# One table of u and v rows: gathers of 8 KB in place of two of 4 KB, and earlier choices

## The chip, the cores and the metric

The kernel runs on all 8 NeuronCores of one Trainium2 chip. Each core computes 64 of the 512 tokens and keeps every weight and table in its own inputs; the cores do not exchange data. The metric is the device time of the slowest core in microseconds, the median of several executions: 452.25 us before the change (3 runs, 452.19 to 452.88). Lower is better.

## The reference, cut to what matters

The layer is a hybrid attention block followed by a product-key expert layer (PEER). Only the second part is touched by the change. All of it is float32.

```python
# D_MODEL 1024, 512 tokens, 8 heads, 128 keys per half, 128*128 = 16384 experts, top 16
q = (ht @ w_pq).reshape(T, 8, 2, 128)
s = einsum('thpd,pnd->thpn', q, sub_keys)            # 128 scores per head and half
sv, si = top_k(s, 16)
cand = sv[..., 0, :, None] + sv[..., 1, None, :]     # 16 x 16 sums
top_s, top_pos = top_k(cand.reshape(T, 8, 256), 16)
ids = take_along_axis(cand_id, top_pos)              # 16 experts per head and token
g = softmax(top_s)
a = gelu(einsum('chkd,cd->chk', peer_u[ids], h))     # one row of u per expert
y = einsum('chk,chkd->cd', g * a, peer_v[ids])       # one row of v per expert
x = x + gt2 * rmsnorm(y, g_post_ffn)
```

Each token needs 8 x 16 = 128 rows of `peer_u` and 128 rows of `peer_v`, each of 1024 floats (4 KB).

## The kernel before, in words

A core's first 200 us are the modulation, the projections, the attention and the output projection, with the weights streamed in rows of 8 and 16 KB. Then comes the expert layer. A partition stands for one token and one head of a pair of heads, so 128 partitions hold 64 tokens x 2 heads, and four pairs of heads (`PAIRS = 4`) follow one another. A "pick" `n` (0 to 63) is one chosen expert per partition; picks 16j to 16j+15 belong to head pair `j`.

For each head pair `j`:

- `queries(j)` (L1219, TensorE): 32 float32 matmuls, seen as 64 in the trace, of the weights `w_pq[j]` with `h2`. The first pair's queries are built another way, from rows (L1207, L1211). ScalarE copies the result (`query_copy`, L602).
- `score_keys(j)` (L1227, TensorE): the queries with the keys, into PSUM bank 4. Before the change it waits until the choice before has read the bank.
- `choose(j)` (VectorE): `level1` (L919 to L935) takes the top 16 of each half, `level2` (L943 to L971) the top 16 of the 256 sums and the ids, `normed_gates` (L977, L978) the softmax, with an exponential on ScalarE (`gates`, L607).

Picks are worked on in groups, `GROUPS = [4] * 14 + [2, 2, 2, 1, 1]`. For each group VectorE computes the dot products of the u rows with `h2` (`expert_dots`, L989), ScalarE the gelu (L631), and VectorE the weights (L997) and a diagonal per pick (L1001, four groups of diagonals deep). TensorE multiplies the v rows by the diagonals into banks 0 and 1 (L1263, 4 matmul records per pick) and so sums over all picks; this frees the pick's v place (`v_used`). The dot product frees the u place (`u_used`).

GpSimd issues the gathers, in order and in one queue: `gather_u(n)` (L444) into 8 places, and `gather_v` (L450) into 10 places, two picks behind u (`V_LAG = 2`). Each is an indirect DMA with one row index per partition: 128 rows of 4 KB. It waits for the ids of its head pair and for a free place, and whatever stands behind it on GpSimd waits too.

The order of the work is written out by hand. Before: VectorE runs `choose(0)`, then the groups, with `choose(1)`, `choose(2)` and `choose(3)` after groups 1, 4 and 8 (`CHOICES`). TensorE runs `queries(1)`, `score_keys(1)`, two small products (L1242, L1247) and `queries(2)`, then the groups, with `score_keys(2)` and `queries(3)` ahead of group 2 and `score_keys(3)` ahead of group 6 (`SCORED`). ScalarE copies the queries of pairs 2 and 3 after the gelu of groups 0 and 5 (`QUERIED`). The query weights of pairs 0 to 3 are loaded after the attention, into memory that other weights held.

After the last product, VectorE and ScalarE normalise, multiply and add (L1019 to L1030), and two DMAs store 128 KB each.

Of the kernel before, what the change touches and what calls it, by code (L numbers as in the profile page):

```python
# [26 lines left out]
P = 128  # L27
# [19 lines left out]
V_LAG = 2  # L47
DIAGS = 4
CHOICES = {1: 1, 4: 2, 8: 3}
QUERIED = {0: 2, 5: 3}  # L50
SCORED = {2: 2, 6: 3}
# [7 lines left out]
A_SLOTS, W_SLOTS, SPLIT_SLOTS, U_SLOTS, V_SLOTS, SQ_SLOTS = 3, 3, 2, 8, 10, 4  # L59
# [57 lines left out]
def build_layer(nc, xt_in, xo_in, vecs, lams, b_f, rel_bias, table, mask_in, own_block_in, w_fl, keys,  # L117
                w_ada, w_v, w_kq, w_o, w_pq, peer_u, peer_v, out):
# [8 lines left out]
    with ExitStack() as ctx:  # L127
# [36 lines left out]
        ctx.enter_context(nc.sbuf_tensor("held_ht", [P, 2 * KD * T], F32))  # L164
# [6 lines left out]
        v_rows = sb("v_rows", [P, V_SLOTS, D])  # L171
# [6 lines left out]
        u_rows = sb("u_rows", [P, U_SLOTS, D])  # L178
# [9 lines left out]
        ctx.enter_context(nc.sbuf_tensor("held_ada", [P, A_SLOTS * 2 * D + TT * D], F32))  # L188
        w_pq_sb = [*w_pq01, w_pq2, w_pq3]

# [52 lines left out]
        ids = sb("ids", [P, PICKS], U32)  # L243
        neg_best = sb("neg_best", [P, 2])
# [20 lines left out]
        vec_loaded, wfl_loaded, keys_loaded = sem("vec_loaded"), sem("wfl_loaded"), sem("keys_loaded")  # L265
# [3 lines left out]
        xo_loaded, lam_loaded = sem("xo_loaded"), sem("lam_loaded")  # L269
# [6 lines left out]
        u_loaded = [sem(f"u_loaded{i}") for i in range(U_SLOTS)]  # L276
        v_loaded = [sem(f"v_loaded{i}") for i in range(V_SLOTS)]
# [18 lines left out]
        x1_ready, x1_sq_ready, x1_sum_mm, x1_inv, x1_rstd = (sem(n) for n in ("x1_ready", "x1_sq_ready", "x1_sum_mm", "x1_inv", "x1_rstd"))  # L296
        h2_ready, h2_twice, h2_rows, x1_rows_mm, x1_rows_out = (sem(n) for n in ("h2_ready", "h2_twice", "h2_rows", "x1_rows_mm", "x1_rows_out"))
        shift_ready, shift_mm, shift_out = sem("shift_ready"), sem("shift_mm"), sem("shift_out")
        x1_scaled, x1_col_mm, x1_col_inv, x1_col_rstd = (sem(n) for n in ("x1_scaled", "x1_col_mm", "x1_col_inv", "x1_col_rstd"))
# [57 lines left out]
        def _(pool):  # L357
# [78 lines left out]
            def gather_u(n):  # L436
# [5 lines left out]
                if n >= U_SLOTS:  # L442
                    pool.wait_ge(u_used, n - U_SLOTS + 1)
                pool.indirect_dma_start(u_rows[:, n % U_SLOTS, :], None, peer_u,  # L444
                                        bass.IndirectOffsetOnAxis(ap=ids[:, n:n + 1], axis=0)).then_inc(u_loaded[n % U_SLOTS], 16)

            def gather_v(n):
                if n >= V_SLOTS:
                    pool.wait_ge(v_used, n - V_SLOTS + 1)
                pool.indirect_dma_start(v_rows[:, n % V_SLOTS, :], None, peer_v,  # L450
                                        bass.IndirectOffsetOnAxis(ap=ids[:, n:n + 1], axis=0)).then_inc(v_loaded[n % V_SLOTS], 16)

            for n in range(PICKS):
                gather_u(n)
                if n >= V_LAG:
                    gather_v(n - V_LAG)
            for n in range(PICKS - V_LAG, PICKS):
                gather_v(n)

        @block.scalar  # L460
        def _(act):
# [16 lines left out]
            act.dma_start(xo[:, :, :], xo_in).then_inc(xo_loaded, 16)  # L478
            act.dma_start(keys_sb[:, :, :], keys).then_inc(keys_loaded, 16)
# [147 lines left out]
            done.then_inc(gate2_ready, 1)  # L627
            for g, size in enumerate(GROUPS):
# [23 lines left out]
        def _(dve):  # L652
# [234 lines left out]
            dve.wait_ge(xo_loaded, 16)  # L887
# [7 lines left out]
            dve.wait_ge(x1_col_mm, 1)  # L895
            mean_and_inverse(rstd_col[:, 0:1], ps[0:OWN, 1, OWN:OWN + 1], D).then_inc(x1_col_inv, 1)

            dve.wait_ge(x1_sum_mm, 1)
            mean_and_inverse(rstd[:, 1, :], ps[:, 0, 0:OWN], D).then_inc(x1_inv, 1)
            dve.wait_ge(x1_scaled, 1)  # L900
            dve.wait_ge(x1_rstd, 1)
# [4 lines left out]
            dve.wait_ge(x1_col_rstd, 1)  # L906
# [7 lines left out]
            def level1(j):  # L914

                s = lambda p: ps[:, 4, p * P:(p + 1) * P]
# [42 lines left out]
            def decode(j, a, b):  # L959
# [12 lines left out]
                                       ALU.mult, ALU.add).then_inc(ids_ready, 1)  # L972

# [30 lines left out]
            choose(0)  # L1004

# [28 lines left out]
        def _(pe):  # L1034
# [187 lines left out]
            def score_keys(j):  # L1222
                pe.wait_ge(query_out, j + 1)
                if j >= 1:
                    pe.wait_ge(level1_done, j)
# [102 lines left out]
```

## Time and profile before

| | |
|---|---|
| time, median of 3 runs | 452.25 us (452.19 to 452.88) |
| span of the profiled execution, slowest of 8 cores | 446.1 us (cores from 428.5 to 446.1 us) |
| the profiled execution's own time | not recorded beside the span |
| busy: TensorE, VectorE, GpSimd, ScalarE | 336.1, 261.7, 156.9, 98.7 us |
| moved by DMA | 123.39 MB, of it 90.55 MB in GpSimd's queue |

The span runs from the first to the last instruction of a core. "Granted clock" is the share of full TensorE clock. The DMA share is the mean busy share of the core's 16 DMA engines.

### The profile page before, as it was taken

The numbers are of one execution on the slowest core, as the hardware profiler recorded it, in microseconds if no ns is written. First come the engines' busy times: TensorE is split into PE (matmuls) and PEld (weight loads), VectorE is DVE, ScalarE is ACT, GpSimd is POOL, SyncE is SP. The second block draws the span as 40 slices with busy tenths as digits, with TensorE's granted clock in tenths as the row PEclk, the third lists the DMA queues.
The fourth block names the chain that finished last, engine by engine and source line by source line (L and its number), as shares of the span: only waits on it lengthen the run. The fifth ranks groups of instructions, "written<-read, shape, count | busy, mean of one in ns | idle before, by whom it ended". The sixth has DMA issues, their size and how long they took to land.

```text
span 446.1 us, 3955 instructions; the slowest of 8 cores (428.5 to 446.1 us)
## 1 busy us (share of the span) xinstructions
PE 336.1 (75%) x1372; PEld 202.8 (45%) x1372; DVE 261.7 (59%) x591; ACT 98.7 (22%) x193; POOL 156.9 (35%) x186
## 2 busy tenths in 40 slices
PE   3437996999999999998700996899575719845874
PEld 1215884878888888836600735432121203211211
DVE  2599675358767897164620599853343497334462
ACT  4334452443233353021200310200000110000012
POOL 2076011001032000000674067177477337477400
PEclk9998999999999999998955999599789869969998
DMA  7995999988889748950599779399999989999951
GB/s 177 319 309 172 284 338 323 318 317 289 294 281 328 249 167 286 338 222 0 165 317 324 278 221 386 149 284 336 331 338 324 388 284 317 308 327 350 361 235 26
DMA packets 27364, 123.39 MB, mean 277 GB/s; under 512 B 3566, under 2 KB 3822, under 8 KB 21840
## 3 DMA queue, kind: packets, MB, share of 16 engines
q0 software_dynamic: 22288, 90.55, 60.6%
q1 hardware_dynamic: 4400, 31.90, 21.6%
q10 hardware_dynamic: 656, 0.69, 0.7%
q8 instruction: 11, 0.18, 0.2%
q14 instruction: 9, 0.07, 0.1%
HBM read 122.84 MB, written 0.29 MB: 276 GB/s over the span
## 4 chain that ended last, share of the span: by engine, by line
PE 43%; DMA 20%; issue 13%; DVE 11%; POOL 10%; another core or an unknown queue 1%; ACT 1%; SPq 0%; DVEq 0%; POOLq 0%
DMA u_rows<-in_peer_u,ids 8%; PE ps L1219 5%; POOL v_rows L450 5%; PE ps L1263 5%; POOL u_rows L444 5%; DMA a_raw<-in_w_ada 5%; PE ps L1039 4%; DMA v_rows<-in_peer_v,ids 4%; PE ps L1040 4%; PE ps L1041 4%; DVE a_raw L694 3%; PE ps L1137 3%; PE ps L1085 3%; DMA xt<-in_xt_in 3%; PE ps L1105 2%
## 5 line engine op out<-in xcount | busy, mean ns | idle before, releaser
L1263 PE MATMUL ps<-v_rows,diag 128*64 128x512 f32 x256 | 126.5, 651 | 42.4 <-DVE diag L1001 23.2
L989 DVE CUSTOM_DVE_ANT_0 u_rows<-u_rows,ps 128x1024 f32<-128x1024 f32 x64 | 76.7, 1219 | 70.9 <-DMA u_rows<-in_peer_u,ids 37.3
L1263 PEld LDWEIGHTS ps<-v_rows,diag 128*64 128x64 f32 x256 | 36.7, 150 | 130.0 <-issue 99.7
L444 POOL DMA_INDIRECT u_rows<-in_peer_u,ids x64 | 60.6, 947 | 84.3 <-DVE ids L971 49.2
L450 POOL DMA_INDIRECT v_rows<-in_peer_v,ids x64 | 60.8, 951 | 52.6 <-PE ps L1263 26.5
L694 DVE CUSTOM_DVE_ANT_0 a_raw<-a_raw,silu_row 128x1024 f32<-128x1024 f32 x48 | 60.2, 1285 | 10.4 <-DMA a_raw<-in_w_ada 10.4
L400 POOL DMA_DIRECT2D a_raw<-in_w_ada x16 | 8.8, 549 | 101.7 <-DVE mod_sum L694 101.7
L1039 PE MATMUL ps<-w_hi,ht_hi 128*128 128x512 f32 x64 | 27.5, 429 | 15.1 <-DVE ht_lo L723 7.6
L631 ACT ACTIVATE act_sb<-dots 128x4 f32<-128x4 f32 (+2 forms) x19 | 3.9, 205 | 146.1 <-issue 81.8
L718 DVE TENSOR_TENSOR w_lo<-w_raw,w_hi 128x1024 fp32r<-128x1024 f32 x16 | 20.7, 1296 | 18.3 <-ACT w_hi L496 18.3
L1219 PE MATMUL ps<-h,w_pq 128*128 128x64 f32 x192 | 24.2, 285 | 5.2 <-issue 5.2
L1040 PE MATMUL ps<-w_lo,ht_hi 128*128 128x512 f32 x64 | 26.8, 419 | 0.0
L1219 PEld LDWEIGHTS ps<-h,w_pq 128*128 128x128 f32 x192 | 23.8, 204 | 6.6 <-issue 6.6
L1041 PE MATMUL ps<-w_hi,ht_lo 128*128 128x512 f32 x64 | 26.5, 415 | 0.0
L1039 PE MATMUL ps<-ht_hi,w_hi 128*128 128x512 f32 x64 | 26.0, 406 | 0.0
L1041 PE MATMUL ps<-ht_hi,w_lo 128*128 128x512 f32 x64 | 25.0, 391 | 0.0
L1040 PE MATMUL ps<-ht_lo,w_hi 128*128 128x512 f32 x64 | 25.0, 390 | 0.0
L1039 PEld LDWEIGHTS ps<-w_hi,ht_hi 128*128 128x128 f32 x64 | 13.2, 206 | 19.3 <-DVE w_lo L718 8.7
L1247 PE MATMUL ps<-product,ones 128*64 128x512 f32 x4 | 3.3, 986 | 23.7 <-issue 23.7
L496 ACT ACTIVATE w_hi<-w_raw 128x1024 fp32r<-128x1024 f32 x16 | 16.8, 1053 | 13.1 <-PE ps L1041 13.0
L997 DVE TENSOR_TENSOR weight<-gate,act_sb 128x4 f32<-128x4 f32 (+2 forms) x19 | 3.1, 164 | 25.5 <-ACT act_sb L631 23.0
L1085 PE MATMUL ps<-h_own,w_raw 128*128 128x64 f32 x128 | 15.4, 273 | 0.0
(230 smaller groups left out, 447.5 us busy)
## 6 DMA issues: line engine op xcount, KB each, us to landing
a_raw<-in_w_ada POOLq DMA_DIRECT2D x16, 1024.0 KB, 7.3
a_raw<-in_w_ada SPq DMA_DIRECT2D x8, 1024.0 KB, 15.6
w_raw<-in_w_kq SPq DMA_DIRECT2D x8, 1024.0 KB, 10.6
w_pq<-in_w_pq SPq DMA_DIRECT2D x4, 2048.0 KB, 13.4
wo_sb<-in_w_o POOLq DMA_DIRECT2D x4, 1024.0 KB, 16.0
w_raw<-in_w_v SPq DMA_DIRECT2D x3, 1024.0 KB, 20.7
xt<-in_xt_in SPq DMA_DIRECT2D x4, 576.0 KB, 9.0
w_raw<-in_w_v SPq DMA_DIRECT2D x2, 512.0 KB, 15.4
```

Source lines behind the costliest of these rows:

```text
L444: pool.indirect_dma_start(u_rows[:, n % U_SLOTS, :], None, peer_u, bass.IndirectOffsetOnAxis(ap=ids[:, n:n + 1], axis=0)).then_inc(u_loade ...
L450: pool.indirect_dma_start(v_rows[:, n % V_SLOTS, :], None, peer_v, bass.IndirectOffsetOnAxis(ap=ids[:, n:n + 1], axis=0)).then_inc(v_loade ...
L496: act.activation(w_hi[:, s % SPLIT_SLOTS, :], w_raw[:, w % W_SLOTS, half * D:(half + 1) * D], ACT.Copy).then_inc(hi_done, 1)
L694: V.tensor_tensor_reduce(tile, tile, silu_row[:, :], 1.0, 0.0, ALU.mult, ALU.add, mod_sum[:, at // KD, at % KD:at % KD + 1]).then_inc(ada_ ...
L718: V.tensor_tensor(w_lo[:, s % SPLIT_SLOTS, :], w_raw[:, w % W_SLOTS, half * D:(half + 1) * D], w_hi[:, s % SPLIT_SLOTS, :].bitcast(F32), A ...
L989: V.tensor_tensor_reduce(u_rows[:, slot, :], u_rows[:, slot, :], ps[:, 5:7, :].rearrange("p a n -> p (a n)"), 1.0, 0.0, ALU.mult, ALU.add, ...
L1039: mm(dst, l_hi, r_hi, start=start, stop=False)
L1040: mm(dst, l_hi, r_lo, start=False, stop=False)
L1041: return mm(dst, l_lo, r_hi, start=False, stop=stop)
L1085: done = mm(ps[:, 2, 0:OWN], w_raw[:, w % W_SLOTS, D + k * P:D + (k + 1) * P], h_own[:, k, :], start=(k == 0), stop=(k == KD - 1))
L1219: done = mm(ps[:, 2, c * OWN:(c + 1) * OWN], w_pq_sb[j][:, k, c, :], h2[:, k, 0, :], start=(k == 0), stop=(k == KD - 1))
L1263: done = mm(ps[0:OWN, half, :], diag[:, g % DIAGS, e, :], v_rows[:, slot, half * HALF:(half + 1) * HALF], start=(n == 0), stop=(n == PICKS ...
```

## The change

The two tables become one, `peer_uv`, in which an expert's row of u and row of v lie side by side (2048 floats, 8 KB). One indirect DMA fetches both, into one of 18 places (`ROW_SLOTS = 18`), where u had 8 and v 10 places of half the size. Some of the places lie where query weights were: place 10 may be written once two query products are done, 14 once three are, 16 once all four are (`ROWS_AFTER`). A place is free again when its v row has been used. The last two picks (`TAIL = 2`) are fetched as single rows of 4 KB, both u rows and then both v rows, with indices that VectorE makes by a shift (`tail_ids`).

The choices move: `choose(1)` comes before the first group, `choose(2)` and `choose(3)` after groups 1 and 2. The scores go to banks 4, 0, 4, 3. TensorE does `score_keys(2)` and `queries(3)` before the first group and `score_keys(3)` ahead of group 1. A few semaphores are merged.

```diff
-V_LAG = 2
-CHOICES = {1: 1, 4: 2, 8: 3}
-QUERIED = {0: 2, 5: 3}
-SCORED = {2: 2, 6: 3}
+CHOICES = {1: 2, 2: 3}
+QUERIED = {0: 2, 1: 3}
+SCORED = {1: 3}
+KEY_BANKS = [4, 0, 4, 3]
-A_SLOTS, W_SLOTS, SPLIT_SLOTS, U_SLOTS, V_SLOTS, SQ_SLOTS = 3, 3, 2, 8, 10, 4
+A_SLOTS, W_SLOTS, SPLIT_SLOTS, SQ_SLOTS = 3, 3, 2, 4
+ROW_SLOTS, TAIL = 18, 2
+WHOLE = PICKS - TAIL
+ROWS_AFTER = {10: 2, 14: 3, 16: 4}
...
+            def slot_free(n):
+
+                if n in ROWS_AFTER:
+                    pool.wait_ge(query_mm, ROWS_AFTER[n])
+                if n >= ROW_SLOTS:
+                    pool.wait_ge(v_used, n - ROW_SLOTS + 1)
+
+            def gather_pair(n):
...
+                slot_free(n)
+                pool.indirect_dma_start(pair_row(n), None, peer_uv,
+                                        bass.IndirectOffsetOnAxis(ap=ids[:, n:n + 1], axis=0)).then_inc(rows_loaded[n % ROW_SLOTS], 16)
+
+            single_rows = peer_uv.rearrange("e (s d) -> (e s) d", s=2)
+
+            def gather_u(i):
+                slot_free(WHOLE + i)
+                pool.indirect_dma_start(u_row(WHOLE + i), None, single_rows,
+                                        bass.IndirectOffsetOnAxis(ap=tail_ids[:, 0, i:i + 1], axis=0)).then_inc(tail_u_loaded[i], 16)
...
+            for n in range(WHOLE):
+                gather_pair(n)
+            pool.wait_ge(ids_ready, TOPK // EARLY + PAIRS + 1)
+            for i in range(TAIL):
+                gather_u(i)
+            for i in range(TAIL):
+                gather_v(i)
...
             choose(0)
+            choose(1)
...
             queries(2)
+            score_keys(2)
+            queries(3)
...
                 if g in SCORED:
                     score_keys(SCORED[g])
-                    if SCORED[g] == 2:
-                        queries(3)
...
-        "peer_u": a["peer_u"][0],
-        "peer_v": a["peer_v"][0],
+        "peer_uv": np.concatenate([a["peer_u"][0], a["peer_v"][0]], axis=1),
```

## Rows read from the trace of the kernel before

**Rows 1.** Spans and mean granted TensorE clock of four cores.
```profile
core 1: 437.5 us, clock 0.897
core 2: 438.0 us, clock 0.922
...
core 5: 446.1 us, clock 0.907
...
core 7: 446.1 us, clock 0.866
```

**Rows 2.** Stretches of cores 0, 1, 4, 5, 7, 7: busy by engine, PEclk, DMA share, GB/s.
```profile
300.00:340.00 40.00, 26.58 (x53) 7.86 (x52) 19.95 (x56) 1.90 (x4) 23.82 (x26) 0.83 0.99 329
...
300.00:340.00 40.00, 28.49 (x56) 8.27 (x55) 18.66 (x53) 1.90 (x4) 25.08 (x27) 0.84 1.01 327
...
50.00:100.00 50.00, 50.00 (x241) 40.28 (x240) 32.07 (x60) 23.18 (x36) 5.43 (x10) 1.00 1.00 329
...
50.00:100.00 50.00, 45.56 (x203) 35.84 (x201) 26.83 (x47) 21.47 (x32) 3.80 (x7) 0.97 0.99 320
...
190.00:195.00 5.00, 4.62 (x12) 1.72 (x13) 4.51 (x8) 0.89 (x2) 0.00 (x0) 1.00 0.97 406
426.00:428.00 2.00, 1.67 (x5) 0.47 (x4) 0.75 (x3) 0.00 (x0) 0.00 (x0) 1.00 1.02 416
```

**Rows 3.** Stretches of core 7 around two pauses of the gathers, columns as before.
```profile
250.00:260.00 10.00, 10.00 (x30) 5.32 (x30) 5.86 (x33) 1.94 (x4) 2.85 (x3) 0.74 0.43 150
280.00:295.00 15.00, 15.00 (x50) 9.60 (x51) 11.68 (x45) 3.17 (x5) 3.73 (x4) 0.69 0.46 163
```

**Rows 4.** TensorE in time, core 1 then core 7: start, us, line, [idle before <-releaser].
```profile
223.61 7.36 PE L1219 MATMUL ps<-h,w_pq 128*128 128x64 f32 x64
...
247.12 0.27 PE L1219 MATMUL ps<-h,w_pq 128*128 128x64 f32 x1 [1.19 <-issue]
247.85 5.40 PE L1219 MATMUL ps<-h,w_pq 128*128 128x64 f32 x25 [0.46 <-issue]
253.18 14.96 PE L1263 MATMUL ps<-v_rows,diag 128*64 128x512 f32 x32
...
268.61 3.01 PE L1219 MATMUL ps<-h,w_pq 128*128 128x64 f32 x26
...
279.75 7.50 PE L1219 MATMUL ps<-h,w_pq 128*128 128x64 f32 x34 [1.20 <-issue]
```

**Rows 5.** GpSimd in time, core 1's first gather, then core 7's.
```profile
214.39 1.03 POOL L444 DMA_INDIRECT u_rows<-in_peer_u,ids  x1 [48.73 <-DVE ids L971]
...
214.22 1.03 POOL L444 DMA_INDIRECT u_rows<-in_peer_u,ids  x1 [48.73 <-DVE ids L971]
...
217.96 0.95 POOL L450 DMA_INDIRECT v_rows<-in_peer_v,ids  x1 [0.27 <-issue]
...
256.39 0.94 POOL L450 DMA_INDIRECT v_rows<-in_peer_v,ids  x1 [14.41 <-PE ps L1263]
...
290.46 0.94 POOL L450 DMA_INDIRECT v_rows<-in_peer_v,ids  x1 [13.95 <-PE ps L1263]
```

**Rows 6.** VectorE and TensorE in time at the end of core 1.
```profile
421.77 1.22 DVE L989 CUSTOM_DVE_ANT_0 u_rows<-u_rows,ps 128x1024 f32<-128x1024 f32 x1 [0.48 <-DMA u_rows<-in_peer_u,ids]
423.47 0.22 DVE L1001 TENSOR_TENSOR diag<-stacked,weight 128x64 f32<-128x64 f32 x1
424.30 1.22 DVE L989 CUSTOM_DVE_ANT_0 u_rows<-u_rows,ps 128x1024 f32<-128x1024 f32 x1 [0.61 <-DMA u_rows<-in_peer_u,ids]
425.53 5.36 PE L1263 MATMUL ps<-v_rows,diag 128*64 128x512 f32 x12 [0.47 <-DMA v_rows<-in_peer_v,ids]
```

**Rows 7.** VectorE in time on core 7, first instructions and ids of one choice.
```profile
254.33 0.49 DVE L919 MAX8 top_v<-ps 128x8 f32<-128x128 f32 x2
...
262.90 0.17 DVE L971 SCALAR_TENSOR_TENSOR ids<-picked 128x16 uint32<-128x16 f32 x1
```

More of the change, by code:

```diff
@@ L187, in build_layer, with pair_row, u_row, v_row @@
             w_pq3 = sb("w_pq3", [P, KD, 4, P], F32, s)
-        ctx.enter_context(nc.sbuf_tensor("held_ada", [P, A_SLOTS * 2 * D + TT * D], F32))
+        rows_ada = sb("rows_ada", [P, 5, 2 * D])
         w_pq_sb = [*w_pq01, w_pq2, w_pq3]
+        row_homes = [*((rows_wo, i) for i in range(4)), *((rows_w, i) for i in range(5)), (rows_ada, 2),
+                     *((rows_ht, i) for i in range(4)), *((rows_ada, i) for i in (0, 1, 3, 4))]
+        def pair_row(n):
+            home, i = row_homes[n % ROW_SLOTS]
+            return home[:, i, :]
+        def u_row(n):
+            return pair_row(n)[:, 0:D]
+        def v_row(n):
+            return pair_row(n)[:, D:]
         with ExitStack() as s:
@@ L275, in build_layer @@
         pq_loaded = [sem(f"pq_loaded{j}") for j in range(PAIRS)]
-        u_loaded = [sem(f"u_loaded{i}") for i in range(U_SLOTS)]
-        v_loaded = [sem(f"v_loaded{i}") for i in range(V_SLOTS)]
+        rows_loaded = [sem(f"rows_loaded{i}") for i in range(ROW_SLOTS)]
+        tail_u_loaded, tail_v_loaded = ([sem(f"tail_{x}_loaded{i}") for i in range(TAIL)] for x in "uv")
         pool_steps, act_steps, dve_steps = sem("pool_steps"), sem("act_steps"), sem("dve_steps")
@@ L441, in gather_u, with gather_v @@
                     pool.wait_ge(ids_ready, n // TOPK + TOPK // EARLY)
[L442 to L458, printed above, removed]
+                slot_free(n)
[6 more added lines that the diff above has]
+                                        bass.IndirectOffsetOnAxis(ap=tail_ids[:, 0, i:i + 1], axis=0)).then_inc(tail_u_loaded[i], 16)
+            def gather_v(i):
+                pool.indirect_dma_start(v_row(WHOLE + i), None, single_rows,
+                                        bass.IndirectOffsetOnAxis(ap=tail_ids[:, 1, i:i + 1], axis=0)).then_inc(tail_v_loaded[i], 16)
+            for n in range(WHOLE):
[5 more added lines that the diff above has]
+                gather_v(i)
         @block.scalar
@@ L627, in _ @@
             done.then_inc(gate2_ready, 1)
+            gates(1)
             for g, size in enumerate(GROUPS):
@@ L905, in _ @@
             dve.wait_ge(shift_out, 1)
[L906 removed]
+            dve.wait_ge(x1_rstd, 1)
             dve.wait_ge(rows_mm, 1)
@@ L972, in decode @@
                                        ALU.mult, ALU.add).then_inc(ids_ready, 1)
+                if j == PAIRS - 1:
+                    dve.wait_ge(ids_ready, TOPK // EARLY + PAIRS - 1)
+                    steps.count(V.tensor_scalar(tail_ids[:, 0, :], ids[:, WHOLE:], 1, None, ALU.logical_shift_left))
+                    V.tensor_scalar(tail_ids[:, 1, :], ids[:, WHOLE:], 1, 1, ALU.logical_shift_left, ALU.bitwise_or).then_inc(ids_ready, 2)
             def normed_gates(j):
@@ L1223, in score_keys @@
                 pe.wait_ge(query_out, j + 1)
-                if j >= 1:
-                    pe.wait_ge(level1_done, j)
+                if KEY_BANKS[j] in KEY_BANKS[:j]:
+                    pe.wait_ge(level1_done, j - 1)
+                if j == PAIRS - 1:
+                    pe.wait_ge(gate2_ready, 1)
                 for p in range(2):
-                    done = mm(ps[:, 4, p * P:(p + 1) * P], query[:, j % 2, p * P:(p + 1) * P], keys_sb[:, p, :], start=True, stop=True)
+                    done = mm(ps[:, KEY_BANKS[j], p * P:(p + 1) * P], query[:, j % 2, p * P:(p + 1) * P], keys_sb[:, p, :], start=True, stop=True)
                 done.then_inc(key_scores, 1)
-            pe.wait_ge(keys_loaded, 16)
+            pe.wait_ge(xo_keys_loaded, 32)
             pe.wait_ge(o_inv, 1)
```

58 lines of the change are left out of this document (31 added, 27 removed).

## The prediction

> **What bounds the kernel now.** I read the spans of the cores first, then the DMA share and rate by stretches, then TensorE in order of time, GpSimd's waits, and the end.
>
> The slowest cores, 5 and 7, have 446.1 us; core 1 has 437.5, core 2 has 438.0 [rows 1]. The profile gives no time of its own beside the span. The median of the runs shown is 452.25, so I take 452.25 - 446.1 = 6.1 us as what lies around the span, and assume that this execution is like the timed ones; a rival drops that.
>
> From about 214 us on the kernel gathers 64 rows of u and 64 of v for each of 128 partitions (64 tokens, each twice): 128 gathers of 128 x 4 KB, 67.1 MB. While they run, the DMA share is 0.99 to 1.01 and a core gets 327 to 329 GB/s [rows 2]. When the neighbour has finished (core 7 at 426 us), the same gathers run at 416 GB/s [rows 2]. So the stage is bound by a rate that two cores share, 329 + 327 = 656 GB/s, and not by GpSimd: an issue costs it 0.95 us and 0.27 us idle [rows 5], 2.44 us per pair, where 1.05 MB takes 1.05/0.328 = 3.2 us.
>
> On core 7 the DMA engines run dry twice [rows 3]: idle (1 - 0.43) x 10 + (1 - 0.46) x 15 = 5.7 + 8.1 = 13.8 us. The reader finds the cause in TensorE: the 64 matmuls of the third query product (head pair 2) take 7.36 us on core 1, but on core 7 single ones come with 1 to 3 us of idle time before them, and the products with v start only at 253.18. The fourth takes 268.61 to 287.25, 18.6 us [rows 4]. Until a product with v has run, no place of v comes free, so GpSimd waits 14.41 and 13.95 us [rows 5] with 18 gathers (9.4 MB, 28.8 us of DMA) as its whole lead. From its first gather to the end core 7 needs 446.1 - 214.2 = 231.9 us, core 1, whose queries run without gaps, 437.5 - 214.4 = 223.1 [rows 1, 5]. Stalls thus cost 8.8 us, 0.64 of the 13.8 us idle; the rest I lay to the shared rate, given by whichever core of the pair pauses.
>
> **The change part by part.** *One gather of 8 KB instead of two of 4 KB.* The bytes are the same. GpSimd issues 62 + 4 = 66 gathers instead of 128. If one with 8 KB rows costs what one with 4 KB costs (1.22 us; no row shows it) it is busy 62 us less; if twice that, nothing is saved. Both are under the 3.2 us of DMA per pair that hide them, so 0 us. The DMA rate: the queue in flight is made of 8 KB packets. Nearest row for rows of that length while both cores stream, 50 to 100 us: 329 + 320 = 649 GB/s at 0.99 [rows 2], 1.1% under 656, or +2.2 us on 67.1/0.328 = 204.6 us. On the other side, with the neighbour quiet, 16 KB rows ran at 406/0.97 = 419 and 4 KB rows at 416/1.02 = 408 [rows 2], 2.6% or -5.3 us. I take 0, nearest to the row in which both cores stream; both ends stay for the range.
>
> The Trainium skill (DMA: Bandwidth & Descriptors, "Why small descriptors are slow (HBM only)") puts a fixed three cycles of overhead on each packet. By that, 4096/32 + 3 = 131 beats become 128 + 1.5 per 4 KB, 1.1% or an estimated 2.3 us less. The trace shows such a gap only while the neighbour is quiet, so it is left out of the sum.
>
> *18 places of pairs.* Lead grows from 28.8 us to 18 x 3.2 = 57.6 us. But pair 14 waits for the third query product and pair 16 for the fourth, as their places hold those weights. Without stalls the fourth is done some 15 us after the second, near 240, and nothing runs dry. With core 7's stalls: 14 pairs are issued by 214.2 + 14 x 1.22 = 231.3, two more once the third queries are done, 253.2 as now; together 16.8 MB, DMA work until 216 + 51.2 = 267. Copy, scores and the fourth queries come next. At the duration of now (18.6 us) they end near 273; but in both stalls of now TensorE recovers some 5 us before the DMA runs dry: at 247.85 and 279.75, where the busy shares of the two stretches, less what follows GpSimd's restart at 256.39 and 290.46, put the dry spell's start near 253 and 284 [rows 3 to 5]. Here that is near 262, and the remaining queries at 7.4 us end at 269.5. I take that. DMA idle is then 269.5 - 267 = 2.5 us (bounds 0 and 6), at 0.64 an excess of 1.6 us (0 to 3.9) instead of 8.8: -7.2 us (-8.8 to -4.9). Afterwards TensorE takes 1.8 us per pair at full clock [rows 6] against 3.2 of DMA and works off 16 pairs that lie ready; the DMA is what is late next.
>
> *Choices earlier.* The second choice moves ahead of the first dot product, the third and fourth behind groups 1 and 2. One takes VectorE from 254.33 to 263.1, about 9 us [rows 7]. Queued behind it are dots, hence gelu, weights and diagonals, and then the freeing of places: covered by the 14 pairs in flight, 0 us. Were that cover gone, it would be 9 us each. Ids of all heads are there long before their gathers. The third head's gates move on ScalarE behind the first groups' gelu, hidden likewise. The fourth query product on TensorE, moved ahead of the first product with v, delay all products by 7.4 us (up to 18.6), covered as above.
>
> *Other banks for scores, merged semaphores, gate copy order.* One wait drops off, and the keys and own x share a semaphore long since raised: 0 us. Two shifts on VectorE for the last two ids are about 0.2 us each, by the row of ids [rows 7], under the gathers.
>
> *The end.* Now u runs ahead of v, so the diagonal of picks 60 and 61 waits before their v; after v of pick 61 come 12 matmuls in 5.36 us, ending at 430.9 on core 1. Gathers land 1.26 us apart (dots at 421.77 and 424.30, two gathers between) [rows 6]. Afterwards the order is pair 61, u62, u63, v62, v63. If v63 lands at 428 as now, pair 61 lands at 428 - 4 x 1.26 = 423.0. Its dot, gelu and diagonal take 421.77 to 423.69, 1.9 us [rows 6]. Four picks of 1.79 us then end at 432.1, that is +1.2 us (bounds 0 and 3).
>
> **Sum.** 446.1 - 7.2 + 1.2 = 440.1; with 6.1 around it 446.2 us. Core 2, which stalls little, would come to 438.0 + 1.2, so it does not overtake.
>
> **Rivals.** *A: the stage was never bound by the stalls in the timed runs.* For it: all four cores of one die, and none of the other, show the gaps, and the clock is lower there (0.866 on core 7, 0.922 on core 2) [rows 1]. Then the span behind 452.25 is core 2's 438.0, the shared rate is used up already, and the lead buys nothing: only the end is left, 452.25 + 1.2 - 0.5 (the few dry microseconds of core 2) = 453. Against it: the two slowest cores are both stalled ones, and three runs agree within 0.15%. 0.22.
>
> *B (slower): the wait for the fourth queries.* Pair 16 and all behind it on GpSimd hang on the last query product, which TensorE now has to bring while the queue is at its deepest. If the gaps last as long as the queue does, both products suffer in full. From the point where the fourth queries end after 267 + 13.8 = 281 us, more is idle than now. At 290 us it is 23 us, excess 14.7: 452.2 + 5.9 + 1.2 = 459. For it: the second stall, right behind the first; against it: TensorE recovered before the DMA ran dry in both. 0.12.
>
> *C: rows of 8 KB move faster*, with the forecast's other steps as they are: 446.2 - 5.3 = 441. For it the 419 against 408; against it the equal rate while both cores stream. 0.16.
>
> **How the numbers follow.** Forecast 0.50, A 0.22, B 0.12, C 0.16. Its own range is 446.2 with the idle bounds (-1.6, +2.3), the end (-1.2, +1.8) and the row rate (+2.2): 444 to 450. The range reaches down to C and up past A: 441 to 454, leaving out most of B and the tails. Taking 0.2% (0.9 us) as what can be told from no change: faster 0.66 (forecast and C), same 0.12 and slower 0.22 (A in two halves, B).
>
> **What would show it.** Right: the DMA share of the slowest core is at least 0.97 in all stretches from 220 us to its last 15 us, the gather stage needs 223 to 226 us from first gather to end, and the span is near 440. A: the span falls by under 2 us and the slowest core had no dry stretch. B: GpSimd waits over 10 us for TensorE at pair 16. C: the rate of a core is over 335 GB/s while its neighbour streams. The end is wrong if the last products start before the diagonal of 60 and 61 is what they wait for. The forecast is wrong if the stalls sit in the stretches with a full queue and still set the end.

## Result and profile after

The changed kernel takes 432.37 us (4 runs, 431.07 to 435.64), the kernel before on the same chip 452.22 us (4 runs, 451.53 to 452.88): a ratio of 0.962, 95% interval 0.951 to 0.974. The change is worth 19.9 us. The forecast was 446.2 us with a range of 441 to 454, so the direction was right and the size was not: the gain is more than three times the forecast 6 us, and the time lies below the range.

The time of a run is 1.7 to 1.9 us above the span of its slowest core (here 435.64 against 433.8). The median of before therefore stands for a span of about 450.4 us, and the profiled execution of before [rows 1] was one of its quicker ones. In 22 of 24 later runs of before, on four chips, the slowest core of one die had 437 to 444 us and that of the other 447 to 461 (in two both had over 449), so in most runs of before one die is slower, at a lower clock, and where it matters I set the quicker die beside the medians. In the four runs of the changed kernel the slowest cores of the two dies are at most 4.6 us apart.

The spans of the profiled execution after, which answer to [rows 1]:

```profile
core 0: 429.2 us, clock 0.879
core 1: 421.8 us, clock 0.885
...
core 4: 433.8 us, clock 0.856
```

Stretches of core 0 (two lines), core 1 (two) and core 4 (three) after, in the columns of [rows 2]:

```profile
300.00:340.00 40.00, 27.77 (x54) 8.04 (x53) 17.20 (x32) 0.62 (x3) 12.80 (x14) 0.87 1.00 332
340.00:380.00 40.00, 29.89 (x54) 8.28 (x52) 17.74 (x32) 0.62 (x3) 13.37 (x15) 0.83 0.98 341
...
300.00:340.00 40.00, 27.20 (x49) 7.79 (x50) 17.94 (x34) 0.83 (x4) 11.32 (x12) 0.83 0.99 332
340.00:380.00 40.00, 28.97 (x56) 8.37 (x57) 17.75 (x32) 0.62 (x3) 11.33 (x12) 0.87 0.99 340
...
245.00:260.00 15.00, 14.53 (x69) 14.34 (x69) 11.48 (x43) 0.68 (x3) 1.89 (x2) 0.50 1.00 345
340.00:380.00 40.00, 29.65 (x55) 8.55 (x54) 16.88 (x33) 0.61 (x3) 11.78 (x13) 0.82 0.99 335
...
266.00:272.00 6.00, 6.00 (x18) 3.61 (x18) 0.95 (x3) 3.10 (x5) 1.89 (x2) 0.50 0.85 269
```

A core gets 332 to 341 GB/s in these stretches where it got 327 and 329 while its neighbour streams [rows 2]; from 300 to 380 us as a whole it is 336 to 338 on each of the eight cores. The long dry stretches (time in which the DMA engines have nothing to do) are gone: where core 7 had shares of 0.43 and 0.46 [rows 3], core 4 has 1.00 from 245 to 260 us and loses (1 - 0.85) x 6 = 0.9 us from 266 to 272.

GpSimd of core 4 after, and then TensorE with the late line of ScalarE, in order of time; they answer to [rows 5] and [rows 4]:

```profile
215.73 1.03 POOL L466 DMA_INDIRECT rows_wo<-in_peer_uv,ids  x1 [48.99 <-DVE ids L1000]
...
232.33 0.94 POOL L466 DMA_INDIRECT rows_ht<-in_peer_uv,ids  x1 [0.30 <-issue]
253.85 0.94 POOL L466 DMA_INDIRECT rows_ada<-in_peer_uv,ids  x1 [20.57 <-PE ps L1255]
...
269.59 0.94 POOL L466 DMA_INDIRECT rows_ada<-in_peer_uv,ids  x1 [13.55 <-PE ps L1255]
```
```profile
234.93 1.07 ACT L650 ACTIVATE x_rows<-ps 64x512 f32<-64x512 f32 x2 [13.59 <-remote]
236.06 3.67 PE L1285 MATMUL ps<-product,ones 128*64 128x512 f32 x4 [14.38 <-ACT x_rows L650]
239.66 13.92 PE L1255 MATMUL ps<-h,w_pq 128*128 128x64 f32 x64
...
255.06 13.75 PE L1255 MATMUL ps<-h,w_pq 128*128 128x64 f32 x64
268.75 6.80 PE L1303 MATMUL ps<-rows_wo,diag 128*64 128x512 f32 x11
```

GpSimd waits 20.57 and 13.55 us for the third and the fourth query product, as rival B said it would, but the 14 and 16 gathers that it has issued by then are 44 and 50 us of transfer (3.14 us each at 334 GB/s), which last until 260 and 266 from a start at 216: the first wait is over before that, the second 3.6 us after by this sum and 0.9 by the stretch above. TensorE still loses 14.38 us before the small product at 236.06, because ScalarE starts `x_rows` late. The two query products, at a granted clock of 0.50 (1.2 GHz), take 13.9 and 13.8 us with no pause inside, where core 7 had single matmuls with pauses between them [rows 4]. But here the third one starts at 239.66, after the 14 gathers have gone out (the last ends at 233.27), so the pauses may have met ScalarE in its place.

### The profile page after: what moved, and what is told of

Its sections match the earlier page's. It is cut to its first block, busy times and chain, and to the rows that moved or that the text cites. A ratio compares the mean times of both kernels' runs of the same rounds, so it can differ in the third digit from the quotient of the medians.

```text
span 433.8 us, 3892 instructions; the slowest of 8 cores (421.8 to 433.8 us)
## 1 busy us (share of the span) xinstructions
PE 351.7 (81%) x1372; PEld 217.7 (50%) x1372; DVE 262.1 (60%) x593; ACT 96.1 (22%) x191; POOL 98.1 (23%) x124
## 3 DMA queue, kind: packets, MB, share of 16 engines
q0 software_dynamic: 13360, 90.55, 63.0%
## 4 chain that ended last, share of the span: by engine, by line
PE 44%; DMA 30%; DVE 14%; issue 4%; another core or an unknown queue 3%; ACT 2%; POOL 1%; SPq 0%; DVEq 0%; POOLq 0%
DMA rows_w<-in_peer_uv,ids 20%; PE ps L1303 12%; PE ps L1255 8%; DMA a_raw<-in_w_ada 8%; DVE a_raw L723 4%; PE ps L1173 3%; PE ps L1075 3%; PE ps L1077 3%; DMA xt<-in_xt_in 3%; PE ps L1076 3%; PE ps L1121 2%; PE ps L1243 2%; PE ps L1216 1%; DVE w_lo L747 1%
## 5 line engine op out<-in xcount | busy, mean ns | idle before, releaser
L1303 PE MATMUL ps<-rows_w,diag 128*64 128x512 f32 x80 | 41.3, 674 | 12.9 <-DVE diag L1036 12.9
L1303 PE MATMUL ps<-rows_ada,diag 128*64 128x512 f32 x64 | 31.8, 644 | 6.5 <-DVE diag L1036 6.5
L1303 PE MATMUL ps<-rows_ht,diag 128*64 128x512 f32 x48 | 25.7, 690 | 9.9 <-DVE diag L1036 9.9
L1024 DVE CUSTOM_DVE_ANT_0 rows_w<-rows_w,ps 128x1024 f32<-128x1024 f32 x20 | 24.0, 1219 | 14.5 <-DMA rows_w<-in_peer_uv,ids 14.5
L1303 PEld LDWEIGHTS ps<-rows_w,diag 128*64 128x64 f32 x80 | 11.8, 153 | 41.0 <-issue 24.4
L1303 PE MATMUL ps<-rows_wo,diag 128*64 128x512 f32 x64 | 30.1, 626 | 1.6 <-DVE diag L1036 1.6
L466 POOL DMA_INDIRECT rows_wo<-in_peer_uv,ids x16 | 15.4, 965 | 61.3 <-DVE ids L1000 49.0
L1024 DVE CUSTOM_DVE_ANT_0 rows_ada<-rows_ada,ps 128x1024 f32<-128x1024 f32 x16 | 19.3, 1219 | 16.4 <-DMA rows_ada<-in_peer_uv,ids 16.4
L1024 DVE CUSTOM_DVE_ANT_0 rows_wo<-rows_wo,ps 128x1024 f32<-128x1024 f32 x16 | 19.1, 1219 | 12.9 <-DMA rows_wo<-in_peer_uv,ids 12.8
L466 POOL DMA_INDIRECT rows_ada<-in_peer_uv,ids x15 | 14.2, 944 | 49.0 <-PE ps L1255 34.1
```

The source lines that it names most:

```text
L466: pool.indirect_dma_start(pair_row(n), None, peer_uv, bass.IndirectOffsetOnAxis(ap=ids[:, n:n + 1], axis=0)).then_inc(rows_loaded[n % ROW_ ...
L1024: V.tensor_tensor_reduce(u_row(n), u_row(n), ps[:, 5:7, :].rearrange("p a n -> p (a n)"), 1.0, 0.0, ALU.mult, ALU.add, dots[:, n:n + 1]).t ...
L1303: done = mm(ps[0:OWN, half, :], diag[:, g % DIAGS, e, :], v_row(n)[:, half * HALF:(half + 1) * HALF], start=(n == 0), stop=(n == PICKS - 1))
```

## Experiments

All times are medians of all runs of that kernel. The kernel before had 453.0, 452.8, 453.0 and 454.7 us beside the four groups of experiments (452.2 beside the first comparison).

**Once more, unaltered.** The changed kernel on another chip.

> The changed kernel unaltered, run beside the others of this set as their yardstick. Every theory expects 431 to 436 us. It also shows how far the span of the slowest core lies below the time in one and the same run: the prediction used 6.1 us, the first runs of the changed kernel suggest 1.8 us (435.64 against 433.8).

432.06 us (4 runs, 429.57 to 450.04, three of them under 433). The gain is not one chip's.

**Two gathers of 4 KB per pair**, the rest as changed: 18 places, new order.

```diff
-                pool.indirect_dma_start(pair_row(n), None, peer_uv,
-                                        bass.IndirectOffsetOnAxis(ap=ids[:, n:n + 1], axis=0)).then_inc(rows_loaded[n % ROW_SLOTS], 16)
+                for row, table in ((u_row(n), peer_u), (v_row(n), peer_v)):
+                    pool.indirect_dma_start(row, None, table,
+                                            bass.IndirectOffsetOnAxis(ap=ids[:, n:n + 1], axis=0)).then_inc(rows_loaded[n % ROW_SLOTS], 16)
```

> The changed kernel with its 18 places and its order of choices, but each pair is fetched by two gathers of 4 KB rows from two tables. Theory S (size: rows of 8 KB, half as many gathers and packets, are what made the gather stage of cores without gaps about 10 us shorter): 440 to 444 us, a streaming core back at about 328 GB/s, and the last 5% of the bytes again taking about 15 us. Theory D (depth: the 18 places keep the 16 DMA engines busy although they run unevenly): no change, 431 to 435 us. Rival (rate and tail have different causes): 435 to 438 us, the rate back at 328 GB/s but the short tail kept.

456.16 us (6 runs, 452.06 to 480.23): all of the gain is gone. It is gone on the quicker die too: in the five runs up to 461 us its slowest core has 440 to 446 us, with the changed kernel 428 to 430. Every core gets 324 to 329 GB/s from 300 to 380 us. A stretch of core 1 (no pauses) and one of core 4, where the transfers are dry in spite of 18 places:

```profile
340.00:380.00 40.00, 26.96 (x49) 7.64 (x48) 15.80 (x29) 0.62 (x3) 22.37 (x25) 0.83 1.00 327
...
258.00:274.00 16.00, 16.00 (x58) 11.80 (x58) 8.66 (x25) 3.35 (x5) 3.82 (x5) 0.58 0.57 183
```

GpSimd and TensorE of core 4 in order of time:

```profile
244.46 0.94 POOL L467 DMA_INDIRECT rows_ht<-in_peer_v,ids  x1 [0.30 <-issue]
253.22 0.94 POOL L467 DMA_INDIRECT rows_ada<-in_peer_u,ids  x1 [7.82 <-PE ps L1254]
...
221.86 9.01 PE L1254 MATMUL ps<-h,w_pq 128*128 128x64 f32 x41
...
248.09 0.27 PE L1254 MATMUL ps<-h,w_pq 128*128 128x64 f32 x1 [1.15 <-issue]
249.50 3.45 PE L1254 MATMUL ps<-h,w_pq 128*128 128x64 f32 x15 [1.14 <-issue]
```

The third query product takes from 221.86 to 252.95, 31 us. The theory that depth ends the stalls fell here: cores 4 to 7 have shares of 0.44 to 0.63 from 258 to 274 us. GpSimd now issues 28 gathers in a row where the kernel before issued 23, and on the cores where it is in pieces the third product takes 27 to 32 us where it took 21 to 26.

**Nine places of 8 KB rows**, new order: `ROW_SLOTS = 9`, `ROWS_AFTER = {}`.

> The changed kernel with 9 places of 8 KB instead of 18, so as many bytes in flight as before the change. Theory S: cores whose TensorE has no gaps keep a stage of 203 to 206 us; only cores with gaps run dry, 8 to 12 us more: 440 to 444 us. Theory D: all cores lose, the tail of the gathers is long again on each, stage 212 to 215 us on cores without gaps, and 445 to 450 us in all. If neither depth nor gaps matter: 432 us.

447.76 us. The rate stays at that of 8 KB rows, but all cores run dry before the first product with v, core 7 most (share and GB/s in the last two columns, 240 to 250 and 250 to 265 us):

```profile
240.00:250.00 10.00, 9.53 (x45) 9.34 (x45) 6.85 (x30) 0.48 (x2) 0.00 (x0) 0.50 0.34 143
250.00:265.00 15.00, 15.00 (x57) 11.81 (x57) 7.09 (x23) 3.35 (x5) 0.56 (x1) 0.53 0.01 1
```

**The old order with 18 places**: the choices, the third and fourth query products, the gates and the score bank as before.

```diff
-CHOICES = {1: 2, 2: 3}
-QUERIED = {0: 2, 1: 3}
-SCORED = {1: 3}
-KEY_BANKS = [4, 0, 4, 3]
+CHOICES = {1: 1, 4: 2, 8: 3}
+QUERIED = {0: 2, 5: 3}
+SCORED = {2: 2, 6: 3}
+KEY_BANKS = [4, 4, 4, 4]
```

> The changed kernel with the choices, queries and scores back in the old order (choices 1, 2, 3 after groups 1, 4, 8; all scores in one bank). Theories S and D: the 18 places cover a choice of 9 us anywhere, so 432 to 436 us. Rival O (the order is what counts, because the fourth query product no longer stands between the products with v): 440 us or more. Pair 16 then waits for a query product that stands behind group 1, which could cost up to 5 us on cores with gaps.

437.77 us (431.92 to 441.13). One of the four runs lies among those of the changed kernel, so that what the order is worth with 18 places isn't settled: 0 to 6 us.

**8 KB rows alone**: nine places and the old order together.

> Rows of 8 KB alone: 9 places of pairs and the old order of choices, so the bytes in flight and the order are those of the kernel before. If size alone gives about 5 us of rate and 6 us of a shorter end: 441 to 445 us where cores have no gaps, and with the dry spells of cores with gaps 444 to 449 us. If the depth is needed for any of it: 450 to 453 us.

434.79 us (433.84 to 437.23), well under what was expected. Joint gathers of 8 KB without more depth and without the new order bring 18.0 of the 20 us. (The fetch of the last two picks and the merged semaphores stay as changed here too.) GpSimd and TensorE of core 5:

```profile
220.77 0.94 POOL L466 DMA_INDIRECT rows_w<-in_peer_uv,ids  x1 [0.27 <-issue]
230.97 0.95 POOL L466 DMA_INDIRECT rows_wo<-in_peer_uv,ids  x1 [9.26 <-PE ps L1301]
...
220.00 7.36 PE L1253 MATMUL ps<-h,w_pq 128*128 128x64 f32 x64
228.76 7.08 PE L1301 MATMUL ps<-rows_wo,diag 128*64 128x512 f32 x16 [1.40 <-DVE diag L1035]
```

Nine gathers go out in 11 us. The first product with v stands at 228.76 (253.18 in [rows 4]) and frees a place before the nine transfers, 28 us of work, are done. Not so on every core: on cores 1 and 3 the third product stands later (226.44 and 232.51), GpSimd waits 24 us, and core 1 is dry for (1 - 0.47) x 15 = 8.0 us:

```profile
235.00:250.00 15.00, 15.00 (x47) 8.29 (x47) 9.80 (x41) 3.44 (x6) 3.77 (x4) 0.75 0.47 147
```

**4 KB rows, nine joint places, old order**: the same with two gathers per pair.

> The changed kernel with two gathers of 4 KB per pair, with 9 places of pairs (as many as before) and with the old order of the choices: what is left of the change is that u and v of a pair are issued together, with 9 joint places instead of 8 and 10 separate ones. Theory S (the size of the packets alone carries the gain, about 18 us of 20): the time is that of the kernel before, 449 to 457 us; a core without gaps gets 329 to 333 GB/s with both cores of a pair streaming and the last tenth of the bytes takes 25 us or more. Theory D (the pairing of the gathers or the other edits carry a part of it): 440 to 447 us.

469.07 us (466.35 to 490.01), slower than before and outside both expectations. In the profiled run the cores of die 0 have 438.5 to 443.3 us, those of die 1 453.4 to 464.6. Two stretches of core 5:

```profile
245.00:260.00 15.00, 15.00 (x72) 8.48 (x72) 13.64 (x49) 3.96 (x8) 5.83 (x7) 1.00 0.46 151
...
275.00:290.00 15.00, 14.42 (x45) 9.54 (x46) 5.50 (x10) 0.20 (x1) 2.49 (x3) 0.58 0.45 161
```

These are the two dry spells of [rows 3] once more. With everything else equal, one gather of 8 KB rows in place of two of 4 KB is worth 34 us here (469.1 against 434.8) and 24 us with 18 places in the new order (456.2 against 432.4). Of the 34 us, about 12 are there on the quicker die as well: its slowest core has 442 to 446 us in all six runs, against 431 to 433 in the runs with 8 KB rows. The rest is on the die with pauses alone, and so is nearly all of the excess over the kernel before, whose quicker die has 437 to 444. Why joint places of two gathers are worse there than 8 and 10 separate ones (452.2 to 454.7) no run isolates; it can be that a u place now stays taken until its v has been used.

**Half gathers**: 124 gathers of 64 rows of 8 KB, two for each of the 62 whole pairs. The upper 64 partitions get the rows of the lower ones, so its output is not the layer's.

```diff
+                for at in (slice(0, OWN), slice(OWN, P)):
+                    pool.indirect_dma_start(pair_row(n)[at], None, peer_uv,
+                                            bass.IndirectOffsetOnAxis(ap=ids[0:OWN, n:n + 1], axis=0)).then_inc(rows_loaded[n % ROW_SLOTS], 16)
```

> The changed kernel, but each pair of rows comes in two gathers of 64 partitions, so the rows stay 8 KB and the number of gathers doubles to 126. Both halves take the indices of the lower 64 partitions, so the upper partitions get the lower ones' rows: the output is not the layer's. Theory P (the size of a packet is what counts: 8 KB rows raise the rate and shorten the end): as the changed kernel, a busy engine at 341 GB/s over 16, the last tenth of the bytes in about 20 us, 431 to 436 us. Theory N (the number of gathers counts, each with its own semaphore writes and its own pass over 16 engines): as with two gathers of 4 KB, the last tenth in 25 us, 440 us or more. Mixed: the rate stays at 341, the end is long: 436 to 440 us.

530.51 us. As a test of the rate it says nothing on packets, as gathers into 64 partitions run at 226 GB/s here with the DMA share at 1.02. It does tell on pauses. A stretch of core 0, then its GpSimd and TensorE in order of time:

```profile
340.00:380.00 40.00, 21.56 (x39) 6.16 (x38) 12.20 (x22) 0.41 (x2) 15.70 (x19) 0.74 1.02 226
```
```profile
247.21 0.89 POOL L467 DMA_INDIRECT rows_ht<-in_peer_uv,ids  x1 [0.30 <-issue]
260.46 0.90 POOL L467 DMA_INDIRECT rows_ada<-in_peer_uv,ids  x1 [12.36 <-PE ps L1256]
...
252.48 0.27 PE L1256 MATMUL ps<-h,w_pq 128*128 128x64 f32 x1 [2.53 <-issue]
...
254.60 5.58 PE L1256 MATMUL ps<-h,w_pq 128*128 128x64 f32 x25 [0.45 <-issue]
```

By 248.1 us 28 gathers have gone out in a row, with as many rows and bytes as the changed kernel's 14; TensorE's matmuls of the third query product come singly, with pauses mostly of 1.1 to 3.0 us, until 254.60. In the profile of the changed kernel the third and the fourth product are one unbroken row of 64 matmuls on every core, but on cores 4 to 7 the third starts after the 14 gathers. Where it starts among them, a kernel with 14 in a row has pauses too, shorter ones. This is core 0 of the kernel with finer last groups (below), whose 14 gathers go out from 207.4 to 225.4 us:

```profile
219.05 4.95 PE L1255 MATMUL ps<-h,w_pq 128*128 128x64 f32 x39
...
226.59 0.26 PE L1255 MATMUL ps<-h,w_pq 128*128 128x64 f32 x1 [1.19 <-issue]
227.29 5.17 PE L1255 MATMUL ps<-h,w_pq 128*128 128x64 f32 x23 [0.44 <-issue]
```

It takes 13.4 us. So more gathers, not more rows or bytes, made the pauses longer. What comes with each gather can't be told apart from it: the queue has 14352 packets here against 13360 in the changed kernel, 16 more for each of the 62 gathers added.

**Short gathers added**: 13 places of 8 KB rows, and behind each gather one of 128 rows of 128 bytes that nobody reads (last groups 2, 2, 1, 1, 1, 1, as in the twin with 14 places below).

```diff
+            short_rows = peer_uv.rearrange("e (s d) -> (e s) d", d=32)
+
+            def gather_short(n):
+                pool.indirect_dma_start(rows_ada[:, 2, 32 * n:32 * n + 32], None, short_rows,
+                                        bass.IndirectOffsetOnAxis(ap=ids[:, n:n + 1], axis=0)).then_inc(short_loaded, 16)
```

> The kernel with 14 places, with 13 instead, and behind each of the 62 gathers of 8 KB rows a second one that fetches 128 rows of 128 bytes which nobody reads. So there are as many gathers and as many packets as with rows of 4 KB, with the bytes of the 8 KB form (1 MB more in all). It is to tell what it is in the 4 KB form that puts pauses into the query products of TensorE on cores 4 to 7 (21 to 32 us for 64 matmuls there, 7.4 or 13.9 us in every kernel with 8 KB rows). Theory N (the number of gathers or of packets does it): the pauses return, the second or third query product takes over 20 us on at least two of the cores 4 to 7, and their spans are over 10 us longer than those of cores 0 to 3. Theory P (long queues of 4 KB packets do it): no query product takes over 16 us on any core, spans of all cores within 9 us. In both the short packets take time of their own on the DMA engines; if one takes a quarter of a 4 KB packet (50 ns), 62 x 8 x 0.05 = 25 us more than the 431.7 us of 14 places, between +5 and +50.

456.85 us (455.24 to 459.84), 25 us over its twin, on a chip on which before has 454.7 us and its longer die is 0 in two of three runs.
The same stretch of core 0 and of core 4, and a later one of core 0:

```profile
245.00:260.00 15.00, 14.53 (x69) 14.34 (x68) 8.83 (x40) 0.48 (x2) 0.00 (x0) 0.50 0.46 156
...
245.00:260.00 15.00, 15.00 (x35) 4.84 (x34) 14.07 (x54) 3.17 (x5) 10.51 (x11) 0.91 0.99 326
...
340.00:380.00 40.00, 28.41 (x55) 8.12 (x53) 16.51 (x30) 0.62 (x3) 26.89 (x29) 0.87 1.00 333
```

GpSimd and TensorE of core 0, then of core 4 (last two lines), in order of time:

```profile
239.77 0.96 POOL L474 DMA_INDIRECT rows_ada<-in_peer_uv,ids  x1 [0.30 <-issue]
267.24 0.95 POOL L467 DMA_INDIRECT rows_wo<-in_peer_uv,ids  x1 [26.52 <-PE ps L1310]
...
224.75 0.22 PE L1262 MATMUL ps<-h,w_pq 128*128 128x64 f32 x1 [1.04 <-issue]
...
244.45 3.67 PE L1262 MATMUL ps<-h,w_pq 128*128 128x64 f32 x16 [1.14 <-issue]
...
241.84 0.95 POOL L474 DMA_INDIRECT rows_ada<-in_peer_uv,ids  x1 [0.30 <-issue]
...
219.39 7.36 PE L1262 MATMUL ps<-h,w_pq 128*128 128x64 f32 x64
```

Theory N holds in its number of gathers, though its place was wrong: I had expected the pauses on cores 4 to 7, and here they are on cores 0 to 3. Core 4 issues the same 26 gathers in a row and does its product in 7.36 us. On core 0 the product is in pieces from 224.75 to 244.45, GpSimd then waits 26.52 us for a place, and the transfers run dry. The rate stays that of 8 KB rows (333 GB/s). The spans of die 0 are 443 to 453 us against 427 to 434 on the other die, where the twin had 421.6 to 428.6 on all cores but one. By the slowest cores of the dies in all runs, the added gathers cost 4 to 8 us on the die without pauses (433 to 436 against 428 to 429), and the rest on the die with them.

The length of the third query product, on cores where it starts while gathers go out and comes in pieces, follows their number: 8 to 15 us with 14 in a row (five kernels with 8 KB rows and 14 or 18 places), 16 to 20 with 18 (4 KB rows, nine joint places), 21 to 26 with 23 (before), 24 to 29 with 26, 25 to 33 with 28. When the pauses end can be read too. The table sets the end of the last gather before GpSimd has to wait beside the start of unbroken work:

| kernel, core | gathers in a row | last one ends | unbroken from | later |
|---|---|---|---|---|
| before, 7 [rows 4, 5] | 23 | 256.39 - 14.41 = 241.98 | 247.85 | 5.9 |
| two gathers of 4 KB, 4 | 28 | 245.40 | 249.50 | 4.1 |
| half gathers, 0 | 28 | 248.10 | 254.60 | 6.5 |
| short gathers, 0 | 26 | 240.73 | 244.45 | 3.7 |
| changed, 4 (`x_rows` on ScalarE) | 14 | 233.27 | 234.93 | 1.7 |

On the other cores with pauses in these runs it is 3.6 to 9.3 us. By the bytes issued and the rates above, the DMA queue still holds 3 us of work or more when the unbroken work starts, so a loaded queue alone does not make the pauses; they go with GpSimd issuing one gather behind another. They do not begin with it, though. On core 7 of before the gathers start at 214.22, and the first half of the third product still comes unbroken:

```profile
227.06 4.19 PE L1219 MATMUL ps<-h,w_pq 128*128 128x64 f32 x32
```

**No single rows at the end**: all 64 picks as whole pairs, `TAIL = 0`.

> The changed kernel with all 64 picks fetched as whole pairs of 8 KB, none as single rows. By the prediction's account of the end the last pair then lands at the same time, its dot, gelu and diagonal (1.9 us) come after it and two picks of 1.8 us follow: from the last byte to the last product about 5.5 us instead of 4.5 us, so 1 us more or no difference that can be timed, 432 to 436 us. Rival: the last four gathers of 4 KB rows are themselves slow, and without them it is 1 to 2 us faster.

433.67 us (432.54 to 434.6), 1.3 us over the changed kernel's own median and within the spread of both.

**Finer last groups.**

```diff
-GROUPS = [4] * 14 + [2, 2, 2, 1, 1]
+GROUPS = [4] * 14 + [2, 2, 1, 1, 1, 1]
```

> The changed kernel with the last six picks in groups 2, 1, 1, 1, 1 instead of 2, 2, 1, 1. If the diagonal of picks 60 and 61 is what the last products wait for, pick 60 starts a pair's landing earlier, about 2.5 us, and the products end up to 1.8 us sooner: 430 to 433 us, from the last byte to the last product 3 us instead of 3 to 6. If not: no change.

> The changed kernel with the last groups 2, 2, 1, 1, 1, 1 instead of 2, 2, 2, 1, 1, once more, on the chip on which 14 places are timed. Expected from its first timing and from its end (last byte to last product 2.9 us instead of 2.9 to 6.2): 429 to 432.5 us, 0.9 to 1.5 us under the changed kernel. If the end is worth nothing: 432 to 433 us.

431.32 us (430.1 to 431.86) and, on another chip, 431.52 us (429.81 to 432.58), against 432.37 and 432.06 of the changed kernel. The end of core 4 of the changed kernel, then that of core 3 with finer groups:

```profile
418.19 0.29 DVE L1036 TENSOR_TENSOR diag<-stacked,weight 128x128 f32<-128x128 f32 x1
...
418.54 7.06 PE L1303 MATMUL ps<-rows_w,diag 128*64 128x512 f32 x12 [2.20 <-DVE diag L1036]
...
425.44 1.88 PE L1303 MATMUL ps<-rows_ada,diag 128*64 128x512 f32 x4
```
```profile
417.55 1.22 DVE L1024 CUSTOM_DVE_ANT_0 rows_ada<-rows_ada,ps 128x1024 f32<-128x1024 f32 x1 [1.24 <-DMA rows_ada<-in_peer_uv,tail_ids]
...
418.88 1.90 PE L1303 MATMUL ps<-rows_w,diag 128*64 128x512 f32 x4 [2.55 <-DMA rows_w<-in_peer_uv,tail_ids]
...
420.62 1.88 PE L1303 MATMUL ps<-rows_ada,diag 128*64 128x512 f32 x4
```

With the finer groups TensorE waits for the rows themselves; before that it had 16 matmuls to do once the joint diagonal of picks 60 and 61 was there. It is the fastest version here, but 0.5 to 1 us is inside the spread of both.

**Fourteen places**, with the finer groups: `ROW_SLOTS = 14`, `ROWS_AFTER = {10: 2}`.

> The changed kernel with 14 places instead of 18, so that no gather waits for the third or the fourth query product, and with the last groups 2, 2, 1, 1, 1, 1. With nine places the new order ran dry for 4.5 to 10 us and took 447.8; with 18 it took 432. If what counts is only that the lead outlasts the choices and query products that the new order sets ahead of the first product with v (they end some 25 to 35 us after the first gather on cores 0 to 3 and up to 55 us after it on cores 4 to 7), 14 places (14 x 3.1 = 43 us) suffice on cores 0 to 3 and fall short by up to 10 us on cores 4 to 7: 431 to 439 us. If the last four places are worth nothing: 431 to 433 us.

431.7 us (5 runs, 431.24 to 441.6). At the median the last four places are worth nothing. In the profiled run (439.25 us) core 7 had a dry stretch, 0.13 of the DMA share from 255 to 270 us, as the expectation put it for the cores with a late fourth product. Two of the five runs were such (439.25 and 441.6), none of the four with 18 places on the same chip; that the last four places are a reserve for them is likely and not shown.

## Why the prediction was wrong, point by point

**The step that failed: 8 KB rows at 0 us.** It was taken as a question of rate alone, with bounds of +2.2 and -5.3, and its value came from a row of direct transfers in another stage (50 to 100 us). Those had 8 KB rows too, and a pair of cores got 649 GB/s; of the gathers with 8 KB rows it gets some 674. Measured with the depth and the order of before it is 18 us (452.8 to 434.8), in two parts:
- On cores without pauses. The first gather of core 1 stands at 214.4 before, and 223.1 us follow; the first of core 4 after stands at 215.73, and 433.8 - 215.7 = 218.1 us follow, that of core 0 at 212.9 and 216.3 us follow. On the die of before without pauses the timed slowest cores have 437 to 444 us, with the change 428 to 434 on both, in seven of eight runs. About 10 us go here. From 327 to 329 GB/s to the mean of the five 40 us stretches shown, 336, it is 67.1/0.328 - 67.1/0.336 = 4.9 us by rate. The rest is argued, not isolated: less idle time within the stage, at its end above all. By the records of the packets, the last tenth of the gathered bytes takes 23 to 28 us on the four cores of before without pauses, 23 to 31 with two gathers of 4 KB, and 19 to 22 after. Rival C had the sign and the rate ("over 335 GB/s while its neighbour streams"; it is 332 to 341), but not this end, and it kept the other steps. By the Trainium skill (DMA: Bandwidth & Descriptors, "Why small descriptors are slow (HBM only)"), whose fixed overhead is for each packet, the rate would give an estimated 2.3 us; the 4.9 us are more.
- On cores with pauses. Fewer gathers in a row make shorter pauses. The slowest core of before has a span of 450.4 us by the median, some 10 us over the other die; after the change no such difference is left in seven of eight runs (in the eighth, 450.04 us, two cores have 440 and 448).

**Depth: -7.2 us by 18 places.** The stalls went, as said, and by the dies of before were worth some 10 us rather than 7.2. But the reason was wrong. With two gathers the same 18 places leave cores 4 to 7 dry (0.57 for 16 us on core 4), and with one gather nine places come within 2.4 us of the changed kernel in the old order. The wrong premise was that the query products keep their times whatever GpSimd does, the third ending at 253.2 "as now". In the rows I quoted, TensorE recovered at 247.85 and 279.75, and GpSimd's last gathers ended at 241.98 and 290.46 - 13.95 = 276.51 [rows 4, 5]: 5.9 and 3.2 us earlier. The prediction set the recovery against the time at which the DMA ran dry and not beside the time at which GpSimd stopped issuing. The lead of before was also not 18 gathers, as it says, but 23, since dot products free places of u meanwhile. That the third and the fourth product of core 4 end at 253.58 and 268.81, where the prediction had 253.2 and 269.5, is luck: they came late and at half clock, without a pause inside. What the places do carry is the new order: with nine of them it costs 447.8 - 434.8 = 13.0 us.

**Earlier choices at 0 us, "were that cover gone, 9 us each".** The 0 holds: with 18 places they cost nothing that can be measured. With nine the cover is gone, and 13 us are lost for three choices and a query product moved ahead, less than 9 us each.

**GpSimd at 0 us.** Right, with a size now: a gather of 8 KB rows costs it 0.94 us as one of 4 KB does [rows 5], and its busy time falls by 58.8 us, from 156.9 to 98.1. (The 62 us of the prediction is a slip: 62 gathers less at 0.95 us are 59.) But this row was not without effect, since it is the length of the burst of gathers that the pauses go with.

**The end at +1.2 us.** The mechanism is seen as predicted: the products of picks 60 and 61 wait for the diagonal (418.54, released by the one of 418.19) and 16 matmuls follow. By the packets, last byte to last product goes from 3.2 us to 2.8 to 6.2, mean 4.5; finer groups take it back to 2.8 to 3.1, but for 4.5 on one core in eight.

**6.1 us around the span.** It is 1.8 us. The assumption behind it, an execution like the timed ones, was wrong, which left the sum itself unchanged (the median less 7.2, plus 1.2) but hid that the stalls of a typical run are larger than those of the profiled one.

**Rivals.** A is refuted in its time (453), but in the old order nine and 18 places of 8 KB rows can't be told apart (434.8 and 437.8), so that depth buys nothing there, as it said; with 4 KB rows no run changes the depth alone. B is refuted in its time (459): the waits of 20.57 and 13.55 us at pairs 14 and 16 are there and cost 0.9 us of transfer. C was the nearest and gave 441. (A in two halves is 0.11 and 0.11, which makes 0.11 for the same time and 0.23 for slower.)

**The signs that were named.** The DMA share is at least 0.98 in the 40 us stretches shown, but 0.85 in the worst one, under the 0.97 asked for. B's sign, a wait of over 10 us at pair 16, came without B's time, so it could not tell B from the forecast. From its first gather to the end the changed kernel takes 212 to 218 us on its cores where 223 to 226 were to show the forecast right: that one alone says that the stage itself got faster.

## What to carry to other kernels

If a row of the next table belongs to the same index, store the two side by side and fetch them with one gather: it halves the number of gathers that GpSimd issues, and here it was worth 18 us by itself, where more places bought nothing in the old order and only paid for the new one. When an engine's work breaks into single instructions with pauses of 1 to 3 us and no releaser, set the times at which the pauses begin and end beside every other engine's activity, GpSimd's issuing too, before taking their length for given. A price from direct transfers was no bound for the indirect ones here (649 against some 674 GB/s for a pair); where the disputed term is the one the change is about, its range must be wide.

## What the runs showed of the hardware that I had not expected

- While GpSimd issues 14 to 28 indirect DMAs in a row, TensorE (and, by the late `x_rows`, ScalarE) of the cores of one die comes to pause, and runs unbroken 1.7 to 9.3 us after the last one; in the profiles the four cores of the other die do the same program without. By the profiles and the spans it is die 1 on two of the four chips and die 0 on the other two, with two exceptions in 24 runs. What links the two is not known. Issuing the same gathers with gaps between them would test it and wasn't tried. Late loading of instructions, a rival, is not settled: from 227 to 253 us the instruction queue of core 7 of before moved one packet, while TensorE paused seven times.
- Indirect gathers of 8 KB rows get 336 to 338 GB/s per core from 300 to 380 us, with both cores of a pair streaming and the DMA share at 0.99; those of 4 KB rows 324 to 329 in the kernel with two gathers and 18 places, at 0.99 to 1.00.
- Gathers into 64 partitions at a time instead of 128 run at 226 GB/s at a DMA share of 1.02.
